# A 31-tap depthwise convolution on TensorE: two taps per matmul, and five channel blocks on TensorE instead of four

**Profiler page.** One profiled execution on the slowest core, in us unless ns is written; L12 is line 12 of the kernel. 1 busy time (PEld: TensorE's weight loads), 2 busy tenths in 40 slices (PEclk: granted clock), 3 DMA queues, 4 the chain that ended last, 5 costly groups with the idle time before them and its releaser, 6 DMA issues.

```text
span 1527.2 us, 21957 instructions
## 1 busy us (share of the span) xinstructions
PE 1497.8 (98%) x7841; PEld 1273.5 (83%) x7841; DVE 1225.4 (80%) x1259; ACT 968.4 (63%) x1069; POOL 120.0 (8%) x99
## 2 busy tenths in 40 slices
PE   8999999999989899999999999999999999999998
PEld 6998999999876878888888888888888888888776
DVE  6996745447787568898898889889889889989885
ACT  6654643344554457777777777677777777777764
POOL 2000111012310100000000000000000000000000
PEclk9999999999988889999999999999999999999999
DMA  9940345444451569989989989998998998998992
GB/s 355 169 141 28 139 152 179 164 150 161 163 176 39 190 263 360 383 307 424 386 317 410 396 307 405 393 369 349 403 376 332 420 376 312 423 369 319 415 368 100
DMA packets 66546, 438.47 MB, mean 287 GB/s; under 512 B 8101, under 2 KB 10405, under 8 KB 15936
## 3 DMA queue, kind: packets, MB, share of 16 engines
q1 hardware_dynamic: 57600, 412.38, 69.4%
q0 software_dynamic: 5552, 19.36, 5.2%
q10 hardware_dynamic: 3344, 6.05, 1.1%
HBM read 423.73 MB, written 15.03 MB: 287 GB/s over the span
## 4 chain that ended last, share of the span: by engine, by line
PE 91%; DVE 3%; DMA 2%; ACT 2%; issue 1%; POOL 1%; ACTq 0%; DVEq 0%; POOLq 0%; SPq 0%
PE bank L390 27%; PE bank L392 26%; PE bank L391 26%; PE bank L448 4%; PE bank L821 2%; DMA land<-in_w_expert 1%; PE bank L668 1%; PE bank L415 1%; PE bank L753 0%; PE bank L642 0%; PE bank L759 0%; DMA bias<-rel_rows 0%; ACT w_hi L888 0%; PE bank L620 0%; DVE raw L1293 0%
## 5 line engine op out<-in xcount | busy, mean ns | idle before, releaser
L1546 DVE TENSOR_TENSOR w_lo<-land,w_hi 128x2048 fp32r<-128x2048 f32 x224 | 504.2, 2287 | 72.7 <-ACT w_hi L1131 71.3
L1131 ACT CAST w_hi<-land 128x2048 fp32r<-128x2048 f32 x224 | 419.0, 1913 | 7.1 <-issue 3.5
L390 PE MATMUL bank<-w_hi,xe_hi 128*128 128x512 f32 x896 | 361.7, 404 | 1.9 <-DVE xe_lo L1634 1.0
L392 PE MATMUL bank<-w_hi,xe_lo 128*128 128x512 f32 x896 | 351.6, 392 | 0.0
L391 PE MATMUL bank<-w_lo,xe_hi 128*128 128x512 f32 x896 | 351.0, 392 | 0.0
L1647 DVE TENSOR_TENSOR d_lo<-land,d_hi 128x2048 fp32r<-128x2048 f32 x112 | 256.7, 2292 | 42.2 <-ACT d_hi L1134 41.4
L1134 ACT CAST d_hi<-land 128x2048 fp32r<-128x2048 f32 x112 | 213.4, 1906 | 120.0 <-PE bank L392 110.2
L392 PEld LDWEIGHTS bank<-w_hi,xe_lo 128*128 128x128 f32 x896 | 168.6, 188 | 36.4
L390 PEld LDWEIGHTS bank<-w_hi,xe_hi 128*128 128x128 f32 x896 | 168.7, 188 | 35.7 <-DVE w_lo L1546 1.3
L391 PEld LDWEIGHTS bank<-w_lo,xe_hi 128*128 128x128 f32 x896 | 169.0, 189 | 32.3
L390 PE MATMUL bank<-d_hi,heT_hi 128*128 128x512 f32 x448 | 177.5, 396 | 1.1 <-DVE heT_lo L1679 1.1
(11 more groups left out here) (285 smaller groups left out, 2068.8 us busy)
## 6 DMA issues: line engine op xcount, KB each, us to landing
land<-in_w_expert SPq DMA_DIRECT2D x336, 1024.0 KB, 7.5
land<-in_w_dense SPq DMA_DIRECT2D x54, 1024.0 KB, 4.9
rel_rows<-rb POOLq DMA_DIRECT2D x1, 3072.0 KB, 36.0
bias<-rel_rows ACTq DMA_DIRECT2D x4, 512.0 KB, 6.5
y_rows<-zero_rows POOLq DMA_DIRECT2D x3, 512.0 KB, 12.2
X<-in_x SPq DMA_DIRECT2D x4, 288.0 KB, 5.6
out_y<-X SPq DMA_DIRECT2D x4, 288.0 KB, 3.4
Us<-in_state POOLq DMA_DIRECT2D x1, 1088.0 KB, 9.8
```

Source lines behind the costliest of these rows:

```text
L390: pe.matmul(out, w[0], x[0], start=start, stop=False)
L392: return pe.matmul(out, w[1], x[0], start=False, stop=stop)
L1131: act.copy(w_hi[n % RING][:], land[(DENSE + u) % LAND][:]).then_inc(hi_done, 1)
L1546: dve.tensor_tensor(w_lo[n % RING][:], land[slot][:], w_hi[n % RING][:].bitcast(F32), ALU.subtract).then_inc(split, 1)
```

**Starting point.**

| what | value |
|---|---|
| time, median of 3 | 1530.37 us (1529.99 to 1530.95) |
| profiled execution: time, span | 1529.3 us, 1527.2 us |
| TensorE matmul busy | 1497.8 us (98%) |
| VectorE busy | 1225.4 us (80%) |
| ScalarE busy | 968.4 us (63%) |
| GpSimd busy | 120.0 us (8%) |
| mean granted TensorE clock | 0.986 |

**Computes.**

```python
D_MODEL = 1024; SEQ = 256; CONV_W = 31

def conv_module(x, prev, g_norm, w_pw1, b_pw1, w_dw, b_dw, g_ln, b_ln, w_pw2, b_pw2):
    h = rms_norm(x, g_norm)
    u = h @ w_pw1 + b_pw1
    a, gt = jnp.split(u, 2, axis=-1)
    u = a * jax.nn.sigmoid(gt)
    full = jnp.concatenate([prev, u], axis=1)
    c = lax.conv_general_dilated(full, w_dw[:, None, :], window_strides=(1,), padding='VALID',
                                 dimension_numbers=('NWC', 'WIO', 'NWC'),
                                 feature_group_count=CONV_CH) + b_dw
    c = jax.nn.silu(layer_norm(c, g_ln, b_ln))
    return x + c @ w_pw2 + b_pw2, full[:, -(CONV_W - 1):]
```

**Patch.** Five channel blocks (1, 3, 4, 6, 7) go to TensorE and three (0, 2, 5) to VectorE. On TensorE each half of a block, 64 channels, is laid on the 128 partitions twice, once shifted by one token, so that one matmul does two taps; its matrix holds 64 columns for even and 64 for odd tokens. A block is then 32 matmuls (four parts of eight) with 128 columns each. The matrices are written partly by ScalarE, in activations of 64 columns, and partly by VectorE (10 of the 20 parts, each in two instructions over 8x64 columns). The doubled and shifted copies of u and of the taps are made by DMAs that GpSimd issues; the four copies of a block's u come after the store of `rel_rows`. The result is brought back to the order of tokens and channels by four activations a block.

```diff
-DVE_CHANNELS = [0, 2, 4, 6]
-PE_CHANNELS = [1, 3, 5, 7]
-CONV_BEHIND = {3: 0, 5: 1, 7: 2}
-TAPS_BEHIND = [9, 3, 3, 33, 3, 33, 3]
-TAPS = 8
+DVE_CHANNELS = [0, 2, 5]
+PE_CHANNELS = [1, 3, 4, 6, 7]
+CONV_BEHIND = {3: 0, 5: 1, 6: 2, 7: 3}
+TAPS_BEHIND = [9, 2, 2, 22, 2, 22, 22]
+PAIRS = (CW + 1) // 2
+PARTS = 4
+PER_PART = 2 * PAIRS // PARTS
+BY_DVE = [(3,), (3,), (2, 3), (1, 2, 3), (1, 2, 3)]
+COPIED = SEQ + CW - 2
...
+        phases_of = [[raw[:, 2 * i + half, 0:COPIED] for half in range(2)] for i in range(2)]
...
# TensorE
-                pe.wait_ge(u_ready, PE_CHANNELS[m] + 1)
-                for g, taps in enumerate(GROUPS):
-                    pe.wait_ge(diag_ready, CW * m + taps[-1] + 1)
-                    for w in taps:
-                        last = pe.matmul(bank[4 + m % 2][:, 0:SEQ], diag[:, g, w - taps[0], :],
-                                         Up[:, PE_CHANNELS[m], w:w + SEQ], start=(w == 0), stop=(w == CW - 1))
+                pe.wait_ge(u_copied[m % 2], 64 * (m // 2 + 1))
+                for q in range(PARTS):
+                    half = q // 2
+                    if q in BY_DVE[m]:
+                        pe.wait_ge(diag_by_dve, made_before(m, q, True))
+                    else:
+                        pe.wait_ge(diag_by_act, made_before(m, q, False))
+                    for i in range(PER_PART):
+                        pair = PER_PART * (q % 2) + i
+                        last = pe.matmul(bank[4 + m % 2][:, P * half:P * half + P], diag[:, q, i, :],
+                                         phases_of[m % 2][half][:, 2 * pair:2 * pair + SEQ - 1:2],
+                                         start=(pair == 0), stop=(pair == PAIRS - 1))
                     last.then_inc(diag_used, 1)
...
# ScalarE
+                for i in range(PER_PART):
+                    at = 2 * (PER_PART * (q % 2) + i)
+                    act.activation(diag[:, q, i, own], twice, ACT.Identity,
+                                   scale=taps_of[:, half, PE_CHANNELS[m], at + 1:at + 2])
+                    last = act.activation(diag[:, q, i, other], twice, ACT.Identity,
+                                          scale=taps_of[:, half, PE_CHANNELS[m], at:at + 1])
+                last.then_inc(diag_by_act, 1)
...
# VectorE
+            def diagonals(m):
+                for q in BY_DVE[m]:
+                    if m >= 1:
+                        dve.wait_ge(diag_used, PARTS * (m - 1) + q + 1)
+                    half = q // 2
+                    first = 2 * PER_PART * (q % 2)
+                    for side, cols in enumerate(halves(half)):
+                        a = first + 1 - side
+                        w = taps_of[:, half, PE_CHANNELS[m], a:a + 2 * PER_PART - 1:2]
+                        last = dve.tensor_tensor(diag[:, q, :, cols], twice.unsqueeze(1).to_broadcast([P, PER_PART, 64]),
+                                                 w.unsqueeze(2).to_broadcast([P, PER_PART, 64]), ALU.mult)
+                    last.then_inc(diag_by_dve, 1)
...
                 if j < KT_D - 1:
-                    for t in taps[sum(TAPS_BEHIND[:j]):sum(TAPS_BEHIND[:j + 1])]:
+                    behind = taps[sum(TAPS_BEHIND[:j]):sum(TAPS_BEHIND[:j + 1])]
+                    for t in behind[:len(behind) - 2]:
                         tap(*t)
+                    if j in CONV_BEHIND:
+                        diagonals(CONV_BEHIND[j] + 1)
+                    for t in behind[len(behind) - 2:]:
+                        tap(*t)
+            diagonals(4)
...
# GpSimd
+            pool.wait_ge(sq_summed, KT_D)
+            pool.memset(taps_of, 0.0).then_inc(taps_zero, 1)
+            pool.wait_ge(taps_zero, 1)
+            for half in range(2):
+                own, other = halves(half)
+                pool.dma_start(taps_of[own, half, :, 1:CW + 1], io["w_dw"][own, :, :]).then_inc(in_taps, 16)
+                pool.dma_start(taps_of[other, half, :, 0:CW], io["w_dw"][own, :, :]).then_inc(in_taps, 16)
             h_lo(0, range(0, KT_D, 2), H_hi, H_lo)
...
+            def copy_phases(m):
+                pool.wait_ge(u_ready, PE_CHANNELS[m] + 1)
+                if m >= 2:
+                    pool.wait_ge(diag_used, PARTS * (m - 1))
+                for half in range(2):
+                    own, other = halves(half)
+                    dst = phases_of[m % 2][half]
+                    pool.dma_start(dst[own, :], Up[own, PE_CHANNELS[m], 0:COPIED]).then_inc(u_copied[m % 2], 16)
+                    pool.dma_start(dst[other, :], Up[own, PE_CHANNELS[m], 1:COPIED + 1]).then_inc(u_copied[m % 2], 16)
+
             pool.wait_ge(rb_ready, 1)
             per_head = P * RLEN
             pool.dma_start(bass.AP(tensor=io["rel_rows"].tensor, offset=0,
                                    ap=[[per_head, NH], [RLEN, P], [1, RLEN]]),
                            rb[:].unsqueeze(1).to_broadcast([NH, P, RLEN])).then_inc(rb_stored, 16)
+            for m in range(len(PE_CHANNELS)):
+                copy_phases(m)
```

More of the change, by code:

```diff
@@ L68 @@
 NOT_HERE = 4096.0
-DVE_CHANNELS = [0, 2, 4, 6]
-PE_CHANNELS = [1, 3, 5, 7]
-CONV_BEHIND = {3: 0, 5: 1, 7: 2}
-TAPS_BEHIND = [9, 3, 3, 33, 3, 33, 3]
-TAPS = 8
+DVE_CHANNELS = [0, 2, 5]
[7 more added lines that the diff above has]
+COPIED = SEQ + CW - 2
 FILL = 5
 PW2_BANK = [0, 1, 2, 3, 4, 5, 2, 3]
-GROUPS = [range(a, min(a + TAPS, CW)) for a in range(0, CW, TAPS)]
 DOWN_UNITS = -(-KT_D * FH // BPU)
@@ L152, in build @@
                          ("win", [P, NB, DS, CW], F32), ("odd", [P, SEQ], F32), ("w_dw", [P, KT_D, CW], F32),
-                         ("diag", [P, len(GROUPS), TAPS, P], F32), ("relb", [NREL, NH], F32),
+                         ("diag", [P, PARTS, PER_PART, P], F32), ("relb", [NREL, NH], F32),
                          ("buckets", [NREL, RLEN], F32), ("rb", [NH, RLEN], F32))
@@ L171, in build @@
         raw_flat = raw[:].rearrange("p a t -> p (a t)")
+        phases_of = [[raw[:, 2 * i + half, 0:COPIED] for half in range(2)] for i in range(2)]
+        twice, b_other = sd[:, 0:64], sd[:, 64:64 + KT_D]
+        taps_of = sq[:].rearrange("p a t -> p (a t)")[:, 0:2 * KT_D * 32].rearrange("p (h k w) -> p h k w", h=2, k=KT_D)
         QZ = raw_flat[:, 0:16 * 64].rearrange("p (n b r) -> p n b r", n=2, b=NB)
@@ L227, in build @@
         sig_ready, u_ready, up_zero = sem("sig_ready"), sem("u_ready"), sem("up_zero")
-        diag_ready, diag_used, cp_ready = (sem(n) for n in ("diag_ready", "diag_used", "cp_ready"))
+        diag_by_act, diag_by_dve, diag_used, cp_ready = (
+            sem(n) for n in ("diag_by_act", "diag_by_dve", "diag_used", "cp_ready"))
+        taps_zero, in_taps, in_b_other, twice_ready = (
+            sem(n) for n in ("taps_zero", "in_taps", "in_b_other", "twice_ready"))
+        u_copied = [sem("u_copied0"), sem("u_copied1")]
         in_dw, cs_ready = (sem(n) for n in ("in_dw", "cs_ready"))
@@ L309, in added, with halves, made_before @@
             return (KT_D - 2) * (q - 2) + k
+        def halves(half):
+            own, other = (slice(64 * h, 64 * h + 64) for h in (half, 1 - half))
+            return own, other
+        def made_before(m, q, by_dve):
+            n = sum(len(parts) if by_dve else PARTS - len(parts) for parts in BY_DVE[:m])
+            return n + sum(1 for p in range(q + 1) if (p in BY_DVE[m]) == by_dve)
         def square_home(q, k):
@@ L468, in _ @@
                     conv(CONV_BEHIND[j])
-            conv(3)
+            conv(4)
             pe.wait_ge(cs_ready, KT_D)
@@ L922, in _, with diagonals @@
             hi_to(RING)
-            def diagonals(m, g):
+            def diagonals(m, q):
+                if q in BY_DVE[m]:
+                    return
                 if m >= 1:
[L926 to L929, removed]
-            def conv_out(m):
[L933 to L937, removed]
+                    act.wait_ge(diag_used, PARTS * (m - 1) + q + 1)
+                half = q // 2
[7 more added lines that the diff above has]
+                last.then_inc(diag_by_act, 1)
+            def conv_out(m):
+                act.wait_ge(diag_used, PARTS * (m + 1))
+                ch = PE_CHANNELS[m]
+                for half in range(2):
+                    own, other = halves(half)
+                    out = bank[4 + m % 2][:, P * half:P * half + P]
+                    act.activation(C[own, ch, 0:SEQ:2], out[own, :], ACT.Identity, bias=v("b_dw", ch)[own, :])
+                    last = act.activation(C[own, ch, 1:SEQ:2], out[other, :], ACT.Identity,
+                                          bias=b_other[other, ch:ch + 1])
+                last.then_inc(cp_ready, 1)
+            act.wait_ge(in_taps, 64)
+            act.wait_ge(in_b_other, 32)
+            act.wait_ge(twice_ready, 1)
             act.wait_ge(h_ready[0], KT_D // 2)
@@ L948, in _ @@
                                bias=v("b_g", j)).then_inc(sig_ready, 1)
-                if j < 2:
-                    diagonals(0, 2 * j)
-                    diagonals(0, 2 * j + 1)
+                if j < 3:
```

(48 more changed lines are left out.)

**Outcome.** The kernel now needs 2.2% more time.

The changed kernel takes 1562.61 us (median of 4, 1562.21 to 1564.61) against 1530.66 us for the kernel before in the same session; the ratio is 1.0219, with a 95% interval of 1.0207 to 1.0232. The change makes the kernel 32 us slower. The profiled execution has a span of 1560.5 us, where before it was 1527.2.

What follows compares the result with a forecast made beforehand. VectorE was taken as the bound, delayed by copies queued behind the rel_rows store: the mean near 154 us against 132, 22 us more, plus some 2 us for added tap loads, none won back, giving 1554 us, range 1538 to 1566.

Steps and rivals of the forecast that it cites:

- The queue serves its transfers in order: GpSimd's queue: the copies wait for the rel_rows store, issued at 41.3 us and landing near 77, and land near 79.
- The first block starts near 79 us and frees VectorE near 86; the added loads ahead of the loop cost some 2 us more: TensorE's first convolution block, due at 49 us, starts 30 us late; VectorE's next matrices need the buffers it frees.
- VectorE then has 66 us of work and ends near 152: VectorE after the first block: taps 28.7 us, splits 9.1, sample convolutions 13, matrix instructions 11.5, small ones 4.
- The mean ends 1.5 us behind VectorE, near 154: End of the convolution stage: three mean matmuls of about 0.5 us follow VectorE, ending near 154 against 132 before.
- Behind the stage nothing wins it back: After the convolution stage: none of the 22 us of delay, or of some 2 us for added tap loads, is recovered.
- The size: Whole kernel: 22 us more at the mean and some 2 us for added tap loads; 1554 us predicted.
- Without the wait the change would bring some 8 us (1522 us), as VectorE would end near 122 and the mean behind it: Strongest opposing case: the queue serves copies beside the store and the first block starts on time; faster given 0.11.

**Why the prediction was right.**

The forecast was a slower kernel, 1554 us with a range of 1538 to 1566, and 1562.6 us was measured. The main cause was the one that it named: the changed kernel's first convolution block needs copies of u that GpSimd issues right behind a 3 MB store in the same queue. They landed 35 to 36.5 us after their issue, and TensorE stood still for 32.2 us. With the store moved behind the copies, and nothing else changed, the kernel took 1529.9 us: the order of the two accounts for 32.7 us, all of the loss. The same move in the kernel before, where nothing in the stage stands behind the store, changed nothing (ratio 1.0002).

Point by point:

- *The queue serves its transfers in order.* This was taken without a row to show it, and held: no packet of the copies started before the store was nearly through. What the forecast lacked is that another queue would not have been enough. With the store issued by ScalarE at the same time, the copies still took 17 to 19 us and the kernel 1547.5 us, because the store had the DMA engines almost to itself for its first 13 to 15 us.
- *The first block starts near 79 us and frees VectorE near 86; the added loads ahead of the loop cost some 2 us more.* It started at 83.0 and ended at 92.4, 4.4 us later than that. The store was issued 2.6 us later than before, since the loop over the blocks starts later (its first sigmoid waits 3.4 us for one of the new small loads), and it took 38.2 us to land instead of 36.0. The block took 9.3 us instead of the forecast 7, because TensorE's granted clock had fallen to half (1.2 GHz) while it stood idle. With the clock at 1.00, in the run with the store behind the copies, the first block took 7.6 us.
- *VectorE then has 66 us of work and ends near 152.* It ended at 160.9. Its work was less, about 59.5 us (160.9 - 92.4 - 9.1): the taps follow each other every 0.40 us, though each shows a duration of 0.48, so that summing durations overstated 60 taps by some 5 us. Two other terms were also a little high by the rows they came from: five sample convolutions at 2.4 us are 12 us and not 13, and a matrix instruction scaled from 1183 ns for 992 elements is 0.61 us and not 0.64. But VectorE stood for 9.1 us waiting for ScalarE, which first brought back the block's result and wrote two of the four parts of the next block's matrices (32 activations, from 93.9 to 101.7 us) before it came to the next weights. The forecast left ScalarE out.
- *The mean ends 1.5 us behind VectorE, near 154.* It ended at 167.8, 6.9 us behind VectorE. The forecast took it that TensorE would be waiting for VectorE's last channel. Instead the last block came last: its u was written near 146.8 us, the copies landed at 154.3, and the block (9.4 us) and the whole mean (3.9 us) followed.
- *Behind the stage nothing wins it back.* Nearly: the stage ends 35.8 us later, the span grows by 33.3 and the median time by 32.0. The first load from the table, at 431.0 us before and 466.7 after, still shows all of the delay; where some 2 to 4 us come back behind that stays open.
- *The size.* The terms explain the 8.6 us by which the forecast was low: the first block 4.4 us later, the wait for ScalarE 9.1, the last block's chain 5.4 (6.9 less 1.5), less 6.5 of overstated VectorE work, make 12.4 us at the end of the stage, of which 3.8 came back (35.8 less 32.0). That the wait for ScalarE, which the forecast did not count, and the work that it counted too high stood against each other is luck; that the copies wait for the store is not.
- *Without the wait the change would bring some 8 us (1522 us), as VectorE would end near 122 and the mean behind it.* The price was wrong: with the store behind the copies the kernel took 1529.9 us, no gain that can be measured. The forecast took VectorE to shed 14.8 us of taps for 12.8 of matrices, by durations. By the spacing of the starts it sheds 12.3 us for 12.0, that is nothing. In that run VectorE ended at 126.8 us against 125.1 before, as its loop starts some 2 us later (the first u at 34.6 us instead of 32.6). And the last block's chain (u at 112.8 us, copies landed at 119.4, a block of 10.2 us at a mean clock of 0.72, the mean) ended at 133.6, against 132.0 before. With 14 of VectorE's taps put off so that this chain starts sooner, the mean ended at 130.3, now waiting for VectorE, and the kernel took 1528.0 us. So five blocks of 7.6 us on TensorE at full clock instead of four of 13.4 are a real saving, and one that this stage has little use for: VectorE is as full as before, and the new way through copies stands at its end.

**What to carry to other kernels.**

Before a small transfer is put on the critical path, list what is issued ahead of it in its queue and how long that takes to land: a 3 MB store that harmed nothing where it stood cost 32.7 us as soon as a 5 us copy stood behind it. Moving the bulk transfer to another queue at the same moment mended only half; issuing it after the urgent ones mended all. When work moves from a full engine to another, subtract what the full one gets back before counting on the gain, and price both by the spacing of their starts and not by their durations (here 12.3 us of taps against 12.0 us of matrices, where the durations said 14.8 against 12.5). Then follow the new chain to the last item of the stage, where nothing hides it.

**What the runs showed of the hardware that was not expected.**

A bulk transfer holds up the other queues at its beginning more than later on. With the store in a queue of its own, two packets of the copies and none of the weights started between 50 and 58 us, while the store's went at some 60 a microsecond over 16 engines; from about 60 us on, 1.4 to 1.5 MB into the store, the three queues shared. In the changed kernel, with the store in GpSimd's queue, a load of weights issued at 49.2 us in another queue started no packet before 63.4 us either, 1.7 MB into the store, and took 22.8 us to land; with the store behind the copies the same load took 4.9 us. What sets the length of this first part stays open.

An idle TensorE pays twice. The granted clock stood at 1.00 over the 20 us before the wait, and the block behind it ran at a mean of 0.80 and took 9.3 us, where a first block at 1.00 took 7.6. The last block, behind an idle stretch of 5 to 6 us, took 9.4 to 10.2 us (mean clock 0.79 in the changed kernel, 0.72 with the store behind the copies); where the wait ahead of it was 3.7 us the clock stayed at 1.00 and it took 7.6 us.
